# A fused decoder step: tile 0's front in another order

**Trace summary.** How to read it: one execution, slowest core, us unless ns; L and a number is a source line. 1 busy time by engine, 2 the same in 40 slices (tenths; PEclk the granted TensorE clock), 3 DMA queues, 4 the chain that set the end, 5 groups by cost and what they waited for, 6 DMA issues and landing times.

```text
span 3633.3 us, 38663 instructions
## 1 busy us (share of the span) xinstructions
PE 2536.8 (70%) x11488; PEld 1409.0 (39%) x11488; DVE 2275.4 (63%) x5446; ACT 797.1 (22%) x2035; POOL 2304.5 (63%) x2068
## 2 busy tenths in 40 slices
PE   7457765778753868877665888856667778776764
PEld 6336443445431534444222544433234333332431
DVE  2484576555788456656887566568863555554784
ACT  1112311232112113321112233221111222221211
POOL 0165754556555577777676766666766777767775
PEclk8778887889876889988787999988877888888677
DMA  5398997978987999999999998999999999999998
GB/s 228 109 347 339 390 370 267 360 280 315 369 298 242 334 411 368 366 392 410 401 377 352 398 377 295 343 388 368 392 348 388 373 396 394 394 370 399 411 396 322
DMA packets 368615, 1278.40 MB, mean 352 GB/s; under 512 B 59308, under 2 KB 77910, under 8 KB 353048
## 3 DMA queue, kind: packets, MB, share of 16 engines
q0 software_dynamic: 297216, 1082.26, 78.4%
q1 hardware_dynamic: 62324, 168.67, 12.2%
q10 hardware_dynamic: 8868, 25.00, 2.1%
HBM read 1262.31 MB, written 13.48 MB: 351 GB/s over the span
## 4 chain that ended last, share of the span: by engine, by line
DVE 37%; PE 26%; DMA 17%; issue 8%; ACT 6%; POOL 4%; SPq 1%; DVEq 0%; ACTq 0%; POOLq 0%
DVE u_ring L1563 14%; PE acc L873 8%; DMA u_ring<-in_expert_u,pick_cur 8%; PE front L572 5%; DMA v_ring<-in_expert_v,pick_cur 5%; DVE si_u L1440 3%; PE front L751 3%; POOL u_ring L1680 2%; DVE sv L1439 2%; DVE work L1440 2%; PE front L698 2%; DVE work L1439 2%; ACT diag L1125 2%; POOL v_ring L1680 1%; PE front L721 1%
## 5 line engine op out<-in xcount | busy, mean ns | idle before, releaser
L873 PE MATMUL acc<-v_ring,diag 128*64 128x512 f32 x4096 | 1187.1, 729 | 667.5 <-ACT diag L1125 473.2
L1680 POOL DMA_INDIRECT v_ring<-in_expert_v,pick_cur x1024 | 1151.0, 1124 | 685.4 <-PE acc L873 419.5
L1680 POOL DMA_INDIRECT u_ring<-in_expert_u,pick_cur x1024 | 1137.7, 1111 | 611.5 <-issue 291.9
L1563 DVE CUSTOM_DVE_ANT_0 u_ring<-u_ring,xn_cur 128x1024 f32<-128x1024 f32 x1024 | 1213.1, 1223 | 420.9 <-DMA u_ring<-in_expert_u,pick_cur 392.5
L873 PEld LDWEIGHTS acc<-v_ring,diag 128*64 128x64 f32 x4096 | 351.8, 166 | 1377.3 <-issue 736.0
L1118 ACT ACTIVATE gelu<-dots 128x4 f32<-128x4 f32 x256 | 52.7, 206 | 1836.2 <-DVE dots L1563 1835.7
L572 PE MATMUL front<-work,w_ring 128*128 128x256 f32 (+4 forms) x1520 | 309.9, 347 | 29.1 <-DMA w_ring<-in_w_pieces 12.8
L1125 ACT ACTIVATE diag<-ident,wgt 128x64 f32<-128x64 f32 x1024 | 269.2, 334 | 179.7 <-DVE wgt L1569 167.8
L572 PE MATMUL front<-mo,w_ring 128*128 128x256 f32 (+4 forms) x1520 | 301.7, 340 | 0.0
L572 PEld LDWEIGHTS front<-work,w_ring 128*128 128x128 f32 (+1 forms) x1520 | 253.1, 205 | 84.3 <-issue 36.0
L572 PEld LDWEIGHTS front<-mo,w_ring 128*128 128x128 f32 (+1 forms) x1520 | 256.4, 204 | 23.2
(11 more groups left out here) (257 smaller groups left out, 2343.1 us busy)
## 6 DMA issues: line engine op xcount, KB each, us to landing
w_ring<-in_w_pieces SPq DMA_DIRECT2D x110, 1024.0 KB, 8.1
u_ring<-in_expert_u,pick_cur POOLq DMA_INDIRECT x1024, 8.9
v_ring<-in_expert_v,pick_cur POOLq DMA_INDIRECT x1024, 7.8
v_ring<-in_w_pieces SPq DMA_DIRECT2D x10, 1024.0 KB, 11.3
x_t<-in_x_prompt SPq DMA_DIRECT2D x16, 512.0 KB
work<-in_cache_ckv SPq DMA_DIRECT2D x64, 128.0 KB
xn_cur<-scratch ACTq DMA_DIRECT2D x14, 512.0 KB, 9.9
w_ring<-in_w_pieces SPq DMA_DIRECT2D x6, 768.0 KB, 8.2
```

The source lines that it names most:

```text
L873: last = nc.tensor.matmul(acc[rows, half, :], diag[:, s % RING, :], v_ring[:, s % RING, half * 512:half * 512 + 512], start=(s < 2), stop= ...
L1563: v.tensor_tensor_reduce(u_ring[:, slot, :], u_ring[:, slot, :], xn2_cur[:, block_of(r), :], 1.0, 0.0, ALU.mult, ALU.add, dots[:, g * G + ...
L1680: pool.indirect_dma_start(ring[:, slot, :], None, a[table][0], bass.IndirectOffsetOnAxis(ap=pick, axis=0)).then_inc(loaded[slot], 16)
```

**Starting point.**

| | before |
|---|---|
| median of three runs | 3636.93 us (3627.57 to 3646.54) |
| the profiled execution | 3635.07 us, span 3633.3 us |
| granted TensorE clock, mean | 0.826 of full speed |
| busy: PE, DVE, ACT, POOL | 2536.8, 2275.4, 797.1, 2304.5 us |
| DMA | 1278.40 MB, mean 352 GB/s |

**Task.**

```python
xn = rmsnorm(xp, g_mix_norm[l])
q_lat, q_rope, ckv, kr, z, z_b = project(xn, pos_p, w_in[l], ...)
o_lat = prompt_attention(q_lat, q_rope, ckv, kr)
y_conv = short_conv(z_ext, conv_w[l])
xp = xp + mix_out(o_lat, y_conv, z_b, ...)      # norms of both halves, then @ w_o
xp = xp + peer_prompt(rmsnorm(xp, g_ffn_norm[l]), ...)
...
q = (x @ w_query).reshape(t, PEER_HEADS, 2, PEER_DK // 2)
s = einsum('thcd,ckd->thck', q, sub_keys)
sv, si = lax.top_k(s, PEER_TOPK)                # 8 heads, 2 x 128 keys, 16 of each
top_s, pos = lax.top_k(cand, PEER_TOPK)         # 16 of the 256 sums
experts = take_along_axis(cidx, pos)
a = gelu(einsum('td,thkd->thk', x, u[experts]))
out = einsum('thk,thkd->td', softmax(top_s) * a, v[experts])
```

**Change tried.** For all units the latent columns of the input projection come first, their norm is split in two stages (`latent_norm`, `latent_scale`), and z and its gate follow. For tile 0 alone: all four heads are scored, masked, normalised and applied at once; the conv half of the mix is squared and normed beside the attention, and its half of the output projection runs before the attention half's; the second norm's scale is left out of the rows that TensorE turns and is put on the key scores by ScalarE; four DMAs instead of VectorE put the normed rows into the two halves of `xn2_cur`; a 1-wide activation (`table_ready`) is put ahead of four norms; the first selection is of one head, the second of one more.

```diff
-IN_COLS = [(704 + 256 * k, 256) for k in range(4)] + [(0, 256), (256, 256), (512, 192)] + [(1728 + 256 * k, 256) for k in range(2)]
-Z_IN, Z_GATE, LATENT, CONV = 0, 2, 4, 7
+IN_COLS = [(0, 256), (256, 256), (512, 192)] + [(704 + 256 * k, 256) for k in range(4)] + [(1728 + 256 * k, 256) for k in range(2)]
+LATENT, Z_IN, Z_GATE, CONV = 0, 3, 5, 7
...
-    return [(0, 2), (2, 4), (4, 8)] if u == 0 else [(0, 4), (4, 8)]
+    return [(0, 1), (1, 2), (2, 4), (4, 8)] if u == 0 else [(0, 4), (4, 8)]
...
 def project_stages(u):
 
     n = len(UNITS[u])
-    return ([(name, i) for i in range(n) for name in ("norm", "turn")] + [("z_in", k) for k in range(2)] + [("z_gate", k) for k in range(2)]
-            + [("latent", k) for k in range(3)] + [("conv", 0), ("latent_norm", 0), ("conv", 1)] + [("kv_rows", i) for i in range(n)])
+    return ([(name, i) for i in range(n) for name in ("norm", "turn")] + [("latent", k) for k in range(3)] + [("z_in", 0), ("latent_norm", 0), ("z_in", 1)]
+            + [("z_gate", k) for k in range(2)] + [("conv", 0), ("latent_scale", 0), ("conv", 1)] + [("kv_rows", i) for i in range(n)])
 
 
 def mix_stages(u):
 
+    if u == 0:
+        return [(name, 0) for name in ("q_proj", "q_latent", "first_heads", "attn", "first_mix", "first_ffn", "ffn_turn")]
...
+START_SLOTS, START_PIECES = 6, N_IN + N_OUT + 2
...
             def kv_rows(u, i):
                 pe.wait_ge(on.kv_normed, u + 1)
                 pe.wait_ge(on.kr_roped, u + 1)
+                pe.wait_ge(on.z_kept, u + 1)
...
+            def first_heads():
+
+                pe.wait_ge(on.qlat_kept, 1)
+                pe.wait_ge(on.q_roped, 1)
+                for h in range(H):
+                    dst = F[0][:, h * P:(h + 1) * P]
+                    for c in range(2):
+                        nc.tensor.matmul(dst, q_lat[:, c, h, :], ckvT[:, c, 0:P], start=(c == 0), stop=False)
+                    last = nc.tensor.matmul(dst, q_ro[:, h, :], krT[:, 0:P], start=False, stop=True)
+                last.then_inc(on.scores_made, H)
+                pe.wait_ge(on.held_squared, 1)
+                nc.tensor.matmul(F[1][:, :], ones[:], W[3][:, 0:512], start=True, stop=True).then_inc(on.held_summed, 1)
+                pe.wait_ge(on.probs_made, H)
+                for h in range(H):
+                    last = nc.tensor.transpose(F[2][:, h * P:(h + 1) * P], W[0][:, h * P:(h + 1) * P], ident[:])
+                last.then_inc(on.probs_turned_a, H)
+                pe.wait_ge(on.probs_kept_a, H)
+                for c in range(2):
+                    for h in range(H):
+                        last = nc.tensor.matmul(F[3 + c][:, h * P:(h + 1) * P], ckv_rows[:, 0, c * P:(c + 1) * P], W[1][:, h * P:(h + 1) * P],
+                                                start=True, stop=True)
+                last.then_inc(on.pv_made, H)
+
+            def first_mix():
+
+                pe.wait_ge(on.mix_squared, 1)
+                nc.tensor.matmul(F[0][:, :], ones[:], W[0][:, 0:512], start=True, stop=True).then_inc(on.mix_summed, 1)
+                pieces = [weights(0, N_IN + j) for j in range(N_OUT)]
+                pe.wait_ge(on.held_normed, 1)
+                for j in range(N_OUT):
+                    for k in range(4, DC):
+                        nc.tensor.matmul(F[1 + j][:, 0:256], W[2][:, k * P:(k + 1) * P], pieces[j][:, k, :], start=(k == 4), stop=False)
+                pe.wait_ge(on.mix_normed, 1)
+                for j in range(N_OUT):
+                    for k in range(4):
+                        last = nc.tensor.matmul(F[1 + j][:, 0:256], W[2][:, k * P:(k + 1) * P], pieces[j][:, k, :], start=False, stop=(k == 3))
+                    last.then_inc(on.w_used, 1)
...
+            def table_ready(col, what):
+
+                nc.scalar.activation(small_col(col), ones[:, 0:1], what)
+
+            def first_heads(own):
+
+                act.wait_ge(on.max_made, H)
+                for h in range(H):
+                    keys = W[0][:, h * P:(h + 1) * P]
+                    last = nc.scalar.activation(keys, keys, ACT.Exp, bias=small_col(C_GM + h), scale=SCALE, accum_out=small_col(C_PL + h))
+                last.then_inc(on.exp_made, H)
+                act.wait_ge(on.held_ms, 1)
+                rsqrt_start(own, W[3][:, 0:512], W[3][:, 512:1024]).then_inc(on.held_rs, 1)
+                act.wait_ge(on.pv_made, H)
+                for c in range(2):
+                    last = nc.scalar.copy(o_lat[:, c * 512:(c + 1) * 512], F[3 + c][:, :])
+                last.then_inc(on.olat_kept, H)
+
+            def place_xn2():
+
+                act.wait_ge(on.xn2_scaled, 1)
+                for i in range(2):
+                    for j in range(2):
+                        act.dma_start(xn2_cur[i * HB:(i + 1) * HB, j, :], xn2_next[j * HB:(j + 1) * HB, :]).then_inc(on.xn2_placed, 16)
...
-                        nc.scalar.copy(W[2][0:rows, 0:cols], F[1][0:rows, 0:cols]).then_inc(on.key_scores_kept, 1)
+                        if u == 0:
+                            act.wait_ge(on.xn2_scaled, 1)
+                            nc.scalar.activation(W[2][:, 0:cols], F[1][:, 0:cols], ACT.Copy, scale=small_col(C_Y2)).then_inc(on.key_scores_kept, 1)
+                        else:
+                            nc.scalar.copy(W[2][0:rows, 0:cols], F[1][0:rows, 0:cols]).then_inc(on.key_scores_kept, 1)
...
+
+            def scale_latents(own, u):
+                T, rows, n = width(u), rows_of(u), len(UNITS[u])
                 dve.wait_ge(on.lat_ms, u + 1)
                 dve.wait_ge(on.lat_rs, u + 1)
                 rs = lat_rs_rows[:, 0:2 * T]
-                sharpen(own, W[3][:, 0:2 * T], rs, W[0][:, 0:2 * T])
+                sharpen(own, W[0][:, 0:2 * T], rs, W[0][:, 2 * T:4 * T])
...
+            def first_heads(own):
+
+                of_head = [P, H, P]
+                probs = split(W[0][:, 0:512], H)
+                dve.wait_ge(on.scores_made, H)
+                v.scalar_tensor_tensor(out=probs, in0=low_keys[:, 0:P].unsqueeze(1).to_broadcast(of_head), scalar=q_limit[:, 0:1],
+                                       in1=split(F[0][:, :], H), op0=ALU.add, op1=ALU.min).then_inc(on.scores_masked, H)
+                dve.wait_ge(on.scores_masked, H)
+                own(v.tensor_reduce(small_col(C_PM, H), probs, AX.X, ALU.max))
+                v.tensor_scalar(small_col(C_GM, H), small_col(C_PM, H), -SCALE, None, ALU.mult).then_inc(on.max_made, H)
+                dve.wait_ge(on.held_summed, 1)
+                mean(W[3][:, 512:1024], F[1][:, :], P).then_inc(on.held_ms, 1)
+                dve.wait_ge(on.exp_made, H)
+                own(v.reciprocal(small_col(C_PLS, H), small_col(C_PL, H)))
+                v.tensor_tensor(probs, probs, small_col(C_PLS, H).unsqueeze(2).to_broadcast(of_head), ALU.mult).then_inc(on.probs_made, H)
+                dve.wait_ge(on.probs_turned_a, H)
+                v.tensor_copy(W[1][:, 0:512], F[2][:, :]).then_inc(on.probs_kept_a, H)
+                dve.wait_ge(on.held_ms, 1)
+                dve.wait_ge(on.held_rs, 1)
+                sharpen(own, W[3][:, 512:1024], W[3][:, 0:512], W[2][:, 0:512])
+                to = W[2][:, 512:1024]
+                own(v.tensor_tensor(to, mix_raw[:, 512:1024], W[3][:, 0:512], ALU.mult))
+                v.tensor_tensor(split(to, 4), split(to, 4), spread_cols(ROW_GOUT + 4, 4, P), ALU.mult).then_inc(on.held_normed, 1)
+
+            def first_mix(own):
+
+                to = W[2][:, 0:512]
+                dve.wait_ge(on.held_normed, 1)
+                dve.wait_ge(on.mix_summed, 1)
+                mean(W[0][:, 0:512], F[0][:, :], P).then_inc(on.mix_ms, 1)
+                dve.wait_ge(on.mix_ms, 1)
+                dve.wait_ge(on.mix_rs, 1)
+                sharpen(own, W[0][:, 0:512], W[1][:, 0:512], to)
+                own(v.tensor_tensor(to, mix_raw[:, 0:512], W[1][:, 0:512], ALU.mult))
+                v.tensor_tensor(split(to, 4), split(to, 4), spread_cols(ROW_GOUT, 4, P), ALU.mult).then_inc(on.mix_normed, 1)
+
+            def first_ffn(own):
+
+                dve.wait_ge(on.w_used, N_IN + N_OUT)
+                dve.wait_ge(on.x_loaded, loaded("rest", 0))
+                for j in range(N_OUT):
+                    cols = slice(j * 256, (j + 1) * 256)
+                    last = v.tensor_tensor(x1_next[:, cols], F[1 + j][:, 0:256], x_t[:, cols], ALU.add)
+                last.then_inc(on.x1_kept, 1)
+                dve.wait_ge(on.x1_kept, 1)
+                v.tensor_tensor(xn2_next, x1_next, g_ffn[:], ALU.mult).then_inc(on.xn2_made, 1)
+                own(v.tensor_tensor_reduce(W[0], x1_next, x1_next, 1.0, 0.0, ALU.mult, ALU.add, small_col(C_SS2)))
+                mean(small_col(C_MS2), small_col(C_SS2), D).then_inc(on.ffn_ms, 1)
+
+            def scale_first_xn2(own):
+
+                dve.wait_ge(on.ffn_ms, 1)
+                dve.wait_ge(on.ffn_rs, 1)
+                sharpen(own, small_col(C_MS2), small_col(C_Y2), small_col(C_T2))
```

(84 more changed lines are left out.)

**Predicted.** The prediction took an unoverlapped chain to bound the front and DMA to bound the rest. Front savings of 33 us plus 9 from the first selection, less 6 given back, made 36 net: 3601 us, range 3582 to 3622.

**Effect.** Run time went up by 0.51%.

The kernel after takes 3654.11 us (median of 10 runs), beside 3635.02 us before: a ratio of 1.0051, with a 95% interval of 1.0037 to 1.0066. It is slower by about half a per cent, although the first gather starts 34.6 us earlier.

A forecast was written before the change was run, and what follows sets the result against it.

The forecast's parts named there:

- what the front loses should move the whole gathered part forward: From the front to the end: time saved before the first gather carries through, as DMA is the limit afterwards; net 36 us.
- The risk that was named: First groups and later units: 16 slots run out before the second selection, later picks delayed; gathers starved by 55 us, 3655 us.
- The chance of 0.04: Whole kernel: the chance given to the change making it slower.
- query projection earlier, latent norm hidden: Front, last projection to query projection: the 8.50 us wait is for the latent norm; 2.5 stay, 6 saved.
- four heads at once: Front, heads of tile 0: 17.90 us in turn becomes one pass with a single chain, estimated at 10; 8 saved.
- mix norm of half the width: Front, mix norm: 14.40 us of 1024-wide work, halved and without one table load, becomes about 8; 6 saved.
- output projection, half of it hidden: Front, output projection: 17.10 us of pure TensorE, half run while the attention half is normed; 10 stay, 7 saved.
- second norm: Front, second norm: of 8.20 us only the add and one multiply stay ahead of the turn; 5 saved.
- one ready table: Start of the front: one activation table made ready saves 1 us more.
- first search and selection: Before the first gather: selecting one head drops 7 us of VectorE search and some 2 of look-up; 9 us earlier.
- the premise that nothing overlaps in the front: Front, until the first gather: each row is one chain through TensorE, VectorE and ScalarE, with nothing overlapping.
- 9 us gained and 6 given back: First selection of one head: gathers 9 us earlier, about 6 lost to the moved head and extra selection among first groups.

**Why the prediction was wrong.**

**The main cause.** The change made the kernel 0.5% slower because it moved VectorE's rotation of the keys ahead of the load that brings its tables. The new order puts the latent columns, and with them the latent norm, first in every unit, not only in tile 0. The cosine and sine tables of a unit, though, stand in the queue of loads behind its seventh weight piece; the weight ring has two places, so that piece waits until the fifth is used up, and the fifth is now a projection behind the latent norm's start. VectorE, which works in order, stood 82.6 us in five units, and the dot products behind the rotation stood with it. With the tables loaded ahead of the weights the kernel took 3611.5 us instead of 3654.1; with the loads left alone and the rotation moved behind z and its gate it took 3611.0 us; the kernel before, with its tables loaded ahead, took 3634.1 us beside 3636.3. So taking the waits away gave back 43 us of the 82.6. Where the rest was made up is shown in part only: the first later unit's wait of 13.6 us left no trace in the start of group 24, which leads the kernel before by 16.2 us with that wait and without it.

The Trainium skill's page "Perfetto Trace Analysis" (Optimization Strategy) says to find an engine's gaps, see which semaphore ends each, and make that dependency start sooner or finish faster. This case agrees: it is the gap of 20.45 us in front of the rotation, ended by the sine table, that named the cause, and an earlier load that took it away.

**The step that failed: "what the front loses should move the whole gathered part forward".** The prediction carried the front's gain to the end and put the cost of the new order in the later units at nothing, though these units use the same stage list. That term measured 43 us: 3654.1 us with the tables behind the seventh weight piece, 3611.5 us with the tables ahead of the weights. Where nothing behind the front waits anew, the step comes out: with the tables first and the first selection of two heads, the lead over the kernel before, 28.3 us at the first dot product, is nearly whole at group 248 of 256 (25.9 us), and the kernel takes 3605.6 us, inside the predicted range. That the DMA share after the front is near 1 (0.98 over the first groups) didn't protect the time: a wait of VectorE holds the places of the gathers' rings, and the gathers wait for those. GpSimd's waits for VectorE's dot products say so, in the kernel before, in the kernel after, and in the kernel after with the tables first (total us, times, longest):

```profile
POOL u_ring L1680 <- DVE dots L1563: 140.8, 35, 13.2
POOL u_ring L1837 <- DVE dots L1722: 189.5, 40, 12.7
POOL u_ring L1837 <- DVE dots L1722: 149.2, 36, 11.5
```

In the kernel after they are 40.3 us longer than with the tables first. That isn't the whole account, since GpSimd's waits for TensorE went the other way (402.9 us in the kernel after, 424.8 with the tables first).

**The risk that was named.** The prediction put the slow side at 3655 us, by a second selection that comes too late and by the new order in the later units. That the time came out within 1 us of it is luck: the 55 us of that case were set and not worked out, and half of its reason failed. The order in the later units did it, but by the tables. The late selection didn't starve the gathers. In the kernel after GpSimd waited for picks twice, 129.8 us for the front and then 0.3 us:

```profile
POOL u_ring L1837 <- DVE pick_cur L1620: 130.1, 2, 129.8
```

And with two heads in the first selection, and nothing else changed, the kernel took 3646.8 us, still more than before. The chance of 0.04 was far too low: the prediction didn't ask which loads that order needs early.

**The front, term by term.** The sum had 42 us up to the first gather (33 and 9); measured were 34.6. Each stretch is compared with its counterpart before; the last is from ScalarE's copy of the first key scores (at 142.12 before, 116.02 after) to the first gather.

| term | predicted, us | measured, us |
|---|---|---|
| query projection earlier, latent norm hidden | 6 | 2.5 (56.71 to 54.23) |
| four heads at once | 8 | 2.5 (17.9 to 15.4) |
| mix norm of half the width | 6 | 5.4 (14.4 to 9.0) |
| output projection, half of it hidden | 7 | 9.8 (17.1 to 7.3) |
| second norm | 5 | 5.5 (8.2 to 2.7) |
| one ready table | 1 | not told apart |
| first search and selection | 9 | 8.5 (22.8 to 14.3) |

The measured terms add up to 34.2. The stretches between them, which the sum left out, make up the rest: from the query projection to the heads 1.6 us less, from the second norm to the first key scores 1.2 us more. Two terms were sized too high. The 8.50 us between the last projection and the query projection, which were taken for a wait, held a projection, and the premise that nothing overlaps in the front fails there: TensorE, VectorE and ScalarE were busy 6.57, 5.61 and 2.91 us of them. TensorE's timeline of the kernel before shows the last convolution piece there.

```profile
49.58 1.16 PE L572 MATMUL front<-work,v_ring 128*128 128x128 f32 x8
50.57 1.06 PE L572 MATMUL front<-mo,v_ring 128*128 128x128 f32 x8
51.46 1.06 PE L572 MATMUL front<-work,v_ring 128*128 128x128 f32 x8
52.36 1.06 PE L572 MATMUL front<-mo,v_ring 128*128 128x128 f32 x8
```

In the new order that piece ends at 52.8, hardly sooner than there (53.4). And four heads at once were guessed at 10 us without adding up their one chain. TensorE's timeline of the kernel after:

```profile
65.33 0.71 PE L733 MATMUL front<-ckvT,rows_next 128*128 128x128 f32 x4 [1.16 <-ACT rows_next L1118]
...
74.26 0.66 PE L740 MATMUL front<-ident,work 128*128 128x128 f32 x4 [3.57 <-DVE work L1426]
75.77 3.79 PE L745 MATMUL front<-work,ckv_rows 128*128 128x128 f32 x16 [0.85 <-DVE work L1428]
80.71 3.78 PE L769 MATMUL front<-mo,w_uv 128*128 128x128 f32 x16 [1.16 <-ACT mo L1055]
```

The four heads' scores take until 70, the softmax 4, and the values another 3.79 us in one piece; in the pass of one head after the other these overlapped in part (busy times of 12.43, 6.12 and 3.12 us in 17.90).

The output projection gave more than was counted, partly by the clock: the 32 matmuls that stay took 7.17 us at a granted clock of 1.00 (2.4 GHz), where the 64 had taken 17.03 us at 0.82 on average. At the rate of the former the 64 would take 14.3 us, so some 2.7 of the 9.8 us came with the clock, by this estimate. The mix norm's term counted one table load as saved; in the kernel before that load already ran while ScalarE waited (at 91.76, the Ln behind it at 96.39), so the 5.4 us are not from there.

**One head in the first selection.** The prediction counted 9 us gained and 6 given back. Gained ahead of the first dot product were 7 to 10 us (a lead of 35.3 us with one head beside 28.3 with two where the tables come first, 35.0 beside 24.6 where they come late), but 19 us were lost again by group 24, where both kernels with two heads lost nothing. The medians say the same, 3611.5 beside 3605.6 and 3654.1 beside 3646.8 us, with intervals that overlap in both pairs. So it brought nothing, and probably cost 6 to 7 us. Busy time between the first dot products of groups 0 and 24 (length; PE, PEld, DVE, ACT, POOL; clock, DMA share, GB/s), in the kernel after and with two heads in its first selection:

```profile
134.80:517.70 382.90, 247.36 (x1333) 159.87 (x1333) 255.19 (x689) 81.35 (x204) 228.05 (x201) 0.82 0.93 354
145.20:509.60 364.40, 239.29 (x1276) 155.43 (x1277) 244.39 (x642) 80.59 (x201) 225.16 (x200) 0.82 0.93 361
```

VectorE has 10.8 us more work there with one head, from the moved search and selection, and the stretch is 18.5 us longer. Whether that work stands on the path, and what the rest is, was not tried.

**What to carry to other kernels.**

When a shared list of stages is put in another order, follow every load that a moved stage needs, back through the queue that issues it: a small table behind a big piece that waits for a free place arrives only when that place is free. Check the order in every unit that uses the list, not only in the one that it was changed for. And before a stretch between two stages is booked as a wait, look at what the busiest engine does in it: 6.57 of 8.50 us here were work.

**What the runs showed of the hardware.**

While DMA is busy, a small table takes long to land. In the kernel after, the sine tables of the five later units (64 partitions, 8 to 256 columns) took a median of 9.1 us from issue to landing, 5.9 to 9.1, with a DMA share of 0.93 or more meanwhile. Tile 0's took 12.9 us before any gather ran, with the share near 1 as well. With the tables loaded ahead of the unit's weights, the five took 6.3 to 11.5 us. The Trainium skill's page "DMA: Bandwidth & Descriptors" (Latency and other measured facts) speaks of a fixed cost of about 2 us. The times here hold the transfer and the queue as well, and no run here tells them apart.

A function that is readied early did not spare its pair's second table: in the kernel after, ScalarE loads a table for Exp, 1.28 us, in each of its 43 pairs of Ln and Exp. The four 1-wide activations moved no more than the first of the two loads, Ln's, off the path, and in the mix norm of the kernel before it was off the path already. There Ln's load ran while ScalarE waited for its input:

```profile
91.76 1.28 ACT L994 ACT_TABLE_LOAD   x1
96.39 1.06 ACT L994 ACTIVATE work<-work 128x1024 f32<-128x1024 f32 x1 [3.35 <-DVE work L1215]
97.47 1.28 ACT L995 ACT_TABLE_LOAD   x1
```

This is ScalarE's timeline of the attention half's norm, in the kernel after:

```profile
87.92 0.63 ACT L1037 ACTIVATE work<-work 128x512 f32<-128x512 f32 x1 [2.80 <-DVE work L1301]
88.57 1.28 ACT L1038 ACT_TABLE_LOAD   x1
89.86 0.63 ACT L1038 ACTIVATE work<-work 128x512 f32<-128x512 f32 x1
90.51 1.28 ACT L1042 ACT_TABLE_LOAD   x1
```

Ln begins with no load ahead of it, Exp waits 1.28 us for one, and the next readying loads Ln's again. The Trainium skill's page "ScalarE: Activation LUTs" (Table sets: the hidden batching unit) lists a set that holds both functions, with one load for the pair; in this case the trace shows two.
